# Five wide tiles taken slice by slice with the narrow block, and more split slots, in an NSA and HGRN2 block on eight cores

## The chip, the cores and the metric

The kernel runs on all 8 cores of one Trainium2 chip. Each core owns 128 of the 1024 token rows, computes everything that its rows need, and talks to no other core. The time is the device time of the slowest core, in microseconds (us). PE is the matmul engine, DVE the vector engine, ACT the scalar engine; SP issues the DMA transfers.

## The reference

One layer: a normalised input goes through one wide projection, whose columns feed a sparse attention (NSA, 8 query heads, 2 key heads of 64) and a gated linear recurrence (HGRN2, 4 heads of 128); their outputs go through `w_out`, and an MLP follows. Everything is fp32.

```python
h = rms_norm(x, attn_norm)                       # x: 1024 x 1024
nq, nkc, nvc, nks, nvs, nkw, nvw, ngate, hq, hf, hi, hg = split(h @ w_in)
kc, ks, kw = [rope(rms_norm(k, k_gain)) for k in (nkc, nks, nkw)]   # q alike
kc = silu((blocks(kc) + pe_k) @ w1_k) @ w2_k     # 32 tokens to one key, vc alike
o_cmp = softmax(q kc) vc                         # also ranks blocks of 64 tokens
o_slc = softmax(q ks[top 16 blocks]) vs[top 16 blocks]
o_win = softmax(q kw[last 512]) vw[last 512]
y_nsa = rms_norm(g0 * o_cmp + g1 * o_slc + g2 * o_win)
y_hg = rms_norm(hgrn2(hq, hf, hi)) * silu(hg)
x = x + concat(y_nsa, y_hg) @ w_out
x = x + square(relu(rms_norm(x) @ w_mlp_in)) @ w_mlp_out
```

## The kernel before

Every fp32 product is made from three passes on PE: each operand is split into a high part (a rounded copy) and a low part (the difference), and high x high, low x high and high x low are summed in PSUM (`three_passes`, L1311). For weights ScalarE makes the high part (`split_high`, L731) and DVE the low part (`split_low`, L508). A weight comes as a "pair", two slices of the 1024 contraction rows, 512 KB. Pairs are loaded by SP's queue, in the order of a list, into four raw buffers (`RAW1`; load i waits until pair i - 4 has been split) and split into a ring of five slots of high and low parts (`RING1`); the MLP has a ring of eight (`RING2`) and 14 raw buffers.

The **load stage** computes keys and values. Its contraction runs over eight slices k of the input. While slices arrive, DVE and ScalarE split them into `hT_high` and `hT_low` and sum their squares, and PE takes the *narrow block* (pairs B: window keys and values and the gates, 256 or 280 columns) for five token tiles, 15 matmuls a slice, each tile in a PSUM bank of its own. When all slices are through, PE takes the *wide block* (pairs A: 512 columns of compressed and sliced keys and values) tile by tile, 24 matmuls each (`block_a(t)`, t = 0 to 7, banks by `A_BANKS`). Between these stand the row sums of squares (L1355) and the transposes of the roots into a row (L1366). The normalisation is applied when a tile leaves PSUM (`evac_a`: ScalarE counts `a_act`, DVE `a_dve`).

**Phase 1** follows a list that a planner, `schedule()`, writes for all engines: projection units (`UNITS`: Q, HF, HQ, HI, HG; 24 matmuls each, L1402), put in small portions ("fill") between the transposes of keys and queries ("pre", L1480: vc, kw, kc, ks, q, in this order), the preparation of key rows ("prep", norm and rope on DVE, L986 to L1011: kw, k0, k1, q), the hidden layer of the compression (L1495, whose weights C pass through the same raw buffers), and 16 rounds of scores, transposed probabilities and values. The planner hands out a pair's split when, by its count, the slot's former pair has been used (`free_at`); `flush` puts these splits into the list ahead of the next piece. Unit Q is the first; it waits for `a_act` and `a_dve`, since its PSUM bank held a wide tile.

After the rounds come the output projection (pairs O), the second norm, and the **MLP** (pairs U and D, 64 of them).

Of the kernel before, what the change touches and what calls it, by code (L numbers as in the profile page):

```python
# [3 lines left out]
F32 = mybir.dt.float32  # L4
# [8 lines left out]
NCORES = 8  # L13
# [75 lines left out]
A_BANKS = [7, 6, 0, 1, 2, 3, 4, 7]  # L89
# [26 lines left out]
AFTER_A = list(PAIRS["Q"])[1:] + [PAIRS["HF"][0]]  # L116
# [6 lines left out]
def schedule():  # L123
# [5 lines left out]
    out, pos, split_next = [], [0], [PAIRS["HF"][1]]  # L129
# [159 lines left out]
def program(nc, xT, x_own, w_b, w_main, w_cmp, c_small, c_rope, c_masks, c_tree, out):  # L289
# [15 lines left out]
    last_slot = W1_AT + 8192 * ((N1 - RING1) % RING1)  # L305
    split2_at = [(RAW1_AT, RAW1_AT + 4096), (4096 * OWN, 32768 + 4096 * OWN), (last_slot, last_slot + 4096), (RAW1_AT + 8192, RAW1_AT + 12288)]
    split2_at += [(a, a + 4096) for a in (W1_AT + 8192 * (n % RING1) for n in range(N1 - 4, N1))]
# [94 lines left out]
    hi1, lo1 = ([sem(f"{n}1_done{i}") for i in range(RING1)] for n in ("high", "low"))  # L402
    hi2, lo2 = ([sem(f"{n}2_done{i}") for i in range(RING2)] for n in ("high", "low"))
# [32 lines left out]
    def split_of(n):  # L436

        if n < N1:
            i = n % RING1
            return wh1[i], wl1[i], hi1[i], lo1[i], n // RING1 + 1  # L440
        i, m = (n - N1) % RING2, n - N1
        return wh2[i], wl2[i], hi2[i], lo2[i], m // RING2 + 1

    def wait_split(eng, n):
        _, _, _, lo, count = split_of(n)
        eng.wait_ge(lo, count)
# [33 lines left out]
    def wait_slot(eng, n):  # L480

        if n < N1:
            if n >= RING1:
                wait_used(eng, n - RING1)
        elif n - N1 in (0, 3):
            for k in (0, 1) if n == N1 else (2, 3):
                wait_split(eng, PAIRS["O"][k])
        elif n - N1 == 1:
            eng.wait_ge(proj_full, FULL_BEFORE_UNITS + len(UNITS))
        elif n - N1 < RING2:  # L490
            wait_used(eng, N1 - RING1 + (0 if n - N1 == 2 else n - N1 - 3))
        else:
            wait_used(eng, n - RING2)

    def split_high(eng, copy, n):
        raw, loaded, count = raw_of(n)
        high, _, hi, _, _ = split_of(n)
        eng.wait_ge(loaded, 16 * count)
        wait_slot(eng, n)
        w = width(n)  # L500
        copy(high[:, 0:w], raw[:, 0:w]).then_inc(hi, 1)

    def split_low(eng, n):
        raw, _, _ = raw_of(n)
        high, low, hi, lo, count = split_of(n)
        eng.wait_ge(hi, count)
        w = width(n)
        eng.tensor_tensor(low[:, 0:w], raw[:, 0:w], high[:, 0:w].bitcast(F32), ALU.subtract).then_inc(lo, 1)  # L508
# [133 lines left out]
    def blk(n, c):  # L642

        h, l, _, _, _ = split_of(n)
        return [w[:, c * BW:(c + 1) * BW] for w in (h, l)]

    with nc.Block() as block:

        @block.sync
        def _(sp):  # L650
# [15 lines left out]

            for k in range(KC):
                if k % 2 == 0:
                    load_raw(k // 2)
                if k == 0:  # L670

                    sp.dma_start(xraw[:, k, W0 * P:], xT[k][:, W0 * P:]).then_inc(x_loaded[k], 16)
                    sp.dma_start(xraw[:, k, 0:W0 * P], xT[k][:, 0:W0 * P]).then_inc(x_rest, 16)
                else:
                    sp.dma_start(xraw[:, k, :], xT[k]).then_inc(x_loaded[k], 16)
            sp.dma_start(rope[:, :, :, :].rearrange("p t s c -> p t (s c)"), c_rope).then_inc(r_loaded, 16)
# [11 lines left out]
            for i in range(RAW1, o_first + 1):  # L688
# [41 lines left out]
        def _(act):  # L730
# [11 lines left out]
            for k in range(KC):  # L742
                if k % 2 == 0:
                    split_high(act, copy, PAIRS["B"][k // 2])
                act.wait_ge(x_loaded[k], 16)
                if k == 0:
                    ht_part(k, slice(W0, NT)).then_inc(ht_win_high, 1)
                    act.dma_start(cst[:, KC:], c_small[:, KC:]).then_inc(c_loaded, 16)
                    act.wait_ge(x_rest, 16)
                    ht_part(k, slice(0, W0)).then_inc(ht_high, 1)  # L750
                else:
                    ht_part(k, slice(0, NT)).then_inc(ht_high, 1)
                if k >= 3:
                    act.wait_ge(acc_step, k - 2)
                act.activation((acc if k == 0 else sqx[k % 2])[:], xraw[:, k, :], ACT.Square).then_inc(sq_made, 1)
            for n in PAIRS["A"]:
                split_high(act, copy, n)
            split_high(act, copy, PAIRS["Q"][0])
            wait_root(act, "rows")
            for i in range(NW):  # L760
                act.wait_ge(proj_full, i + 1)
                act.activation(kk[:, KWT + i, :], ps[:, i, 0:P], ACT.Copy, scale=rstd(W0 + i)).then_inc(b_out, 1)
                act.wait_ge(pool_set, 4)
                act.activation(V[:, NT + i, :, 0:DK], ps[:, i, P:2 * P].rearrange("p (g d) -> p g d", g=NG), ACT.Copy,
                               scale=rstd(W0 + i)).then_inc(b_out, 1)
# [26 lines left out]
            for t in range(4):  # L792
                evac_a(t)
            prep("kw")
# [152 lines left out]
        def _(dve):  # L947
# [24 lines left out]
            for n in list(PAIRS["A"]) + [PAIRS["Q"][0]]:  # L972
                split_low(dve, n)
            dve.wait_ge(sums_full, 1)
            roots.mark(dve.tensor_copy(rt[:, 0, 0:NT], ps[:, 5, 0:NT]))
# [331 lines left out]
        def _(pe):  # L1307
# [10 lines left out]
            for k in range(KC):  # L1318
# [4 lines left out]
                h, l, _, _, _ = split_of(n)  # L1323
                for i in range(NW):
                    w = BWID if i == NW - 1 else 2 * P
                    b = [x[:, k % 2 * BWID:k % 2 * BWID + w] for x in (h, l)]
                    ins = three_passes(ps[:, i, 0:w], hT(k, W0 + i), b, k == 0, k == KC - 1)
                    if k == KC - 1:
                        ins.then_inc(proj_full, 1)
                if k % 2 and k < KC - 1:  # L1330
                    ins.then_inc(w_used, 1)

            def block_a(t):
                if t in (2, 3, 4, 5, 6):
                    pe.wait_ge(b_out, 2 * A_BANKS[t] + 2)
                    if A_BANKS[t] == NW - 1:
                        pe.wait_ge(gates_out, 1)
                elif t == 7:
                    pe.wait_ge(a_act, 2)
                    pe.wait_ge(a_dve, 1)  # L1340
                for k in range(KC):
                    n = PAIRS["A"][k // 2]
                    if t == 0 and k % 2 == 0:
                        wait_split(pe, n)
# [5 lines left out]
            block_a(0)  # L1350

            pe.wait_ge(acc_step, KC - 1)
            pe.wait_ge(pool_set, 2)
            for t in range(NT):
                ins = nc.tensor.matmul(ps[:, 5, t:t + 1], acc[:, t * P:(t + 1) * P], ones[:], start=True, stop=True)  # L1355
            ins.then_inc(sums_full, 1)
            block_a(1)
            block_a(2)
            block_a(3)
# [5 lines left out]
            for t in range(NT):  # L1365
                ins = nc.tensor.transpose(ps[:, 5 + t // 4, t % 4 * P:(t % 4 + 1) * P], rstd(t).to_broadcast([P, P]), eye)  # L1366
# [10 lines left out]
            def unit_step(idx, s):  # L1377
# [32 lines left out]
            def scores(r):  # L1410
# [294 lines left out]
```

## Time and profile before

| | us |
|---|---|
| runs of the kernel | 403.39 and 405.08, median 404.23 |
| the profiled execution, slowest core | 403.81 |
| span of core 0, the slowest | 401.9 |
| spans of the eight cores | 397.1 to 401.9 |
| PE busy on core 0 | 374.2 (93%) |
| DVE busy, ScalarE busy | 261.8 (65%), 195.0 (49%) |

The profile is of one execution on core 0, and its times count from the span's start. PE's share of 93% is a mean over the load stage, phase 1 and the MLP.

### The profile page before, as it was taken

To read this page: it belongs to the slowest core of one execution; us is meant where nothing else is said; L and a number is where in the kernel's file an instruction comes from. 1 tells how busy PE (TensorE), PEld (TensorE's weight loads), DVE (VectorE), ACT (ScalarE), POOL (GpSimd) and SP (SyncE) were. 2 spreads that over 40 slices of the span, in tenths; PEclk is the share of its full clock that TensorE was granted. 3 is DMA by queue.
4 is the path that set the end of the run, shared out by engine and by line. 5 is a ranking of instruction groups with operands and counts; after the bars stand their busy time and mean duration, and the time that the engine had idled before them with its cause. 6 is when DMAs were issued, how large, how long until landed. Compare 5 with 4: busy or idle time off the path is not lost.

```text
span 401.9 us, 5329 instructions; the slowest of 8 cores (397.1 to 401.9 us)
## 1 busy us (share of the span) xinstructions
PE 374.2 (93%) x1999; PEld 311.5 (77%) x1999; DVE 261.8 (65%) x480; ACT 195.0 (49%) x284; POOL 6.4 (2%) x16
## 2 busy tenths in 40 slices
PE   2788999997999999998999999999878999999996
PEld 2677888876878787876888988888655888888885
DVE  2896339578563646567545422326697998999982
ACT  5883422572143422254222012325874999999670
POOL 0000000000000000014000000000000000000000
PEclk9999999998999999999999999999989999999999
DMA  7996200291350101014322122232646699999961
GB/s 200 320 322 183 85 0 0 61 257 49 110 205 2 52 0 54 2 52 138 118 104 65 43 106 104 106 104 86 229 155 213 219 321 329 342 347 302 337 262 52
DMA packets 17448, 60.66 MB, mean 151 GB/s; under 512 B 2064, under 2 KB 2320, under 8 KB 17424
## 3 DMA queue, kind: packets, MB, share of 16 engines
q1 hardware_dynamic: 17136, 60.07, 45.0%
q8 instruction: 16, 0.26, 0.3%
q10 hardware_dynamic: 288, 0.26, 0.2%
q14 instruction: 8, 0.07, 0.1%
HBM read 59.80 MB, written 0.52 MB: 150 GB/s over the span
## 4 chain that ended last, share of the span: by engine, by line
PE 73%; DVE 13%; DMA 6%; ACT 4%; issue 3%; SPq 1%; ACTq 0%; DVEq 0%
PE ps L1311 37%; PE ps L1402 19%; PE ps L1455 5%; PE ps L1439 3%; DMA x_raw<-xT 3%; DMA w_raw<-w_main 3%; DVE w_low L508 2%; DVE v_low L508 2%; DVE squares_sum L959 2%; PE ps L1495 2%; PE ps L1534 2%; PE ps L1554 1%; ACT w_high L731 1%; ACT probs L876 1%; PE ps L1625 1%
## 5 line engine op out<-in xcount | busy, mean ns | idle before, releaser
L508 DVE TENSOR_TENSOR v_low<-v_raw,v_high 128x1024 fp32r<-128x1024 f32 x68 | 79.7, 1222 | 4.4 <-ACT v_high L731 4.2
L731 ACT ACTIVATE v_high<-v_raw 128x1024 fp32r<-128x1024 f32 x68 | 68.1, 1054 | 6.5 <-DMA v_raw<-w_main 6.0
L876 ACT ACTIVATE probs<-ps,negmax 128x1024 f32<-128x1024 f32 (+2 forms) x24 | 16.9, 739 | 94.8 <-DVE negmax L1079 94.8
L1311 PE MATMUL ps<-w_high,hT_high 128*128 128x512 f32 (+2 forms) x104 | 38.1, 366 | 13.6 <-DVE hT_low L952 12.0
L508 DVE TENSOR_TENSOR w_low<-w_raw,w_high 128x1024 fp32r<-128x1024 f32 (+1 forms) x32 | 37.0, 1173 | 15.7 <-ACT w_high L731 15.2
L1402 PE MATMUL ps<-w_high,hT_high 128*128 128x512 f32 x88 | 36.5, 415 | 1.7 <-DVE w_low L508 1.7
L731 ACT ACTIVATE w_high<-w_raw 128x1024 fp32r<-128x1024 f32 (+1 forms) x32 | 31.7, 1006 | 11.9 <-DMA w_raw<-w_main 7.9
L1311 PE MATMUL ps<-w_low,hT_high 128*128 128x512 f32 (+2 forms) x104 | 37.0, 356 | 0.0
L1311 PE MATMUL ps<-w_high,hT_low 128*128 128x512 f32 (+2 forms) x104 | 36.9, 355 | 0.0
L1402 PE MATMUL ps<-w_low,hT_high 128*128 128x512 f32 x88 | 36.5, 415 | 0.0
L1402 PE MATMUL ps<-w_high,hT_low 128*128 128x512 f32 x88 | 35.7, 405 | 0.0
L1311 PEld LDWEIGHTS ps<-w_high,hT_high 128*128 128x128 f32 x104 | 20.2, 194 | 17.8 <-issue 11.5
L1079 DVE CUSTOM_DVE_ANT_0 ps<-ps,masks 128x1024 f32<-128x1024 f32 (+2 forms) x24 | 17.9, 774 | 23.2 <-PE ps L1311 23.2
L1311 PE MATMUL ps<-v_high,x1T_high 128*128 128x512 f32 x64 | 26.0, 406 | 1.8 <-DVE x1T_low L1265 1.6
L1455 PEld LDWEIGHTS ps<-v_rows,probs_T 128*128 128x128 f32 x208 | 25.4, 191 | 1.7 <-issue 0.5
L1402 PE MATMUL ps<-hT_low,w_high 128*128 128x512 f32 x64 | 26.6, 416 | 0.0
L1402 PE MATMUL ps<-hT_high,w_high 128*128 128x512 f32 x64 | 26.4, 412 | 0.0
L1402 PE MATMUL ps<-hT_high,w_low 128*128 128x512 f32 x64 | 25.7, 401 | 0.0
L1455 PE MATMUL ps<-v_rows,probs_T 128*128 128x65 f32 x208 | 25.0, 271 | 0.1
L1311 PE MATMUL ps<-v_high,x1T_low 128*128 128x512 f32 x64 | 25.1, 392 | 0.0
L1311 PE MATMUL ps<-v_high,hiddenT_high 128*128 128x512 f32 x64 | 25.0, 391 | 0.0
L1311 PE MATMUL ps<-v_low,x1T_high 128*128 128x512 f32 x64 | 24.9, 390 | 0.0
(214 smaller groups left out, 709.1 us busy)
## 6 DMA issues: line engine op xcount, KB each, us to landing
v_raw<-w_main SPq DMA_DIRECT2D x68, 512.0 KB, 9.7
w_raw<-w_main SPq DMA_DIRECT2D x28, 512.0 KB, 4.9
x_raw<-xT SPq DMA_DIRECT2D x7, 512.0 KB, 12.4
w_raw<-w_cmp SPq DMA_DIRECT2D x4, 512.0 KB, 6.0
w_raw<-w_b SPq DMA_DIRECT2D x4, 280.0 KB, 9.6
x<-x_own SPq DMA_DIRECT2D x1, 512.0 KB, 6.1
out<-x SPq DMA_DIRECT2D x2, 256.0 KB, 2.1
tree_masks<-c_tree SPq DMA_DIRECT2D x1, 448.0 KB, 4.1
```

The costliest lines, as they stand in the source:

```text
L508: eng.tensor_tensor(low[:, 0:w], raw[:, 0:w], high[:, 0:w].bitcast(F32), ALU.subtract).then_inc(lo, 1)
L731: copy = lambda o, i: act.activation(o, i, ACT.Copy)
L876: ins = act.activation(probs[:, c:c + w], SCORES[:, c:c + w], ACT.Exp, bias=negmax[:, 2 * i + n:2 * i + n + 1], scale=-1.0)
L959: dve.tensor_tensor(acc[:], acc[:], sqx[k % 2][:], ALU.add).then_inc(acc_step, 1)
L1079: ins = dve.tensor_tensor_reduce(sv, sv, masks[:, m:m + w], -1.0, 3.0e38, ALU.add, ALU.min, negmax[:, 2 * r + n:2 * r + n + 1])
L1311: ins = nc.tensor.matmul(o, a[i], b[j], start=first and n == 0, stop=last and n == 2, skip_group_check=True)
L1402: ins = nc.tensor.matmul(o, a, b, start=s == 0, stop=s == UNIT_MM - 1, skip_group_check=True)
L1439: ins = nc.tensor.transpose(ps[0:keys, 4, n * P:(n + 1) * P], probs[:, c:c + keys], eye)
L1455: ins = nc.tensor.matmul(ps[:, 6, o:o + DK + 1], pT[0:keys, n // 4, n % 4 * P:(n % 4 + 1) * P], v, start=n == 0 or tiles[n - 1][3] != whic ...
L1495: ins = nc.tensor.matmul(ps[:, HID_BANK[kv], 0:NG * CW - 1], raw1[c % RAW1][:, n % 8 * P:(n % 8 + 1) * P], pairs[:, kv, n % 8, :, :].rearr ...
L1534: ins = nc.tensor.matmul(ps[:, 7, h * P:(h + 1) * P], hk[:, h, :], (qf if i == 0 else hq)[:, h, :], start=True, stop=True, skip_group_chec ...
L1554: ins = nc.tensor.matmul(ps[:, 7, cols], kdT[:, i % 2, cols], vs_[:, i % 2, cols], start=i == 0 and h == 0, stop=i == OWN - 1, skip_group_ ...
```

## The change

In the load stage the loads of A and B alternate, A's splits are made inside the loop over the slices, and PE takes in every slice first the five narrow tiles, then the first five (`FIRST_A`) of the eight wide tiles. For that the narrow tiles share banks 0 to 2, two to a bank, and the wide ones have banks 3 to 7, 2, 0, 1. The row sums move into the last slice, the transposes of the roots behind tile 5. Unit Q, whose bank 0 now belongs to tile 6, waits for counts 14 and 7 of `a_act` and `a_dve` in place of 6 and 3. The split of Q2 goes behind the copies of the roots on DVE. The rings get seven and ten slots; waits on a slot's own semaphores become waits on one running count of high parts and one of low parts. The MLP's ten slots lie in memory that phase 1 leaves free at other times than before. The arithmetic is the same.

```diff
-RING1, RAW1 = 5, 4
-RING2, RAW2 = 8, 14
-RAW_ORDER = [("B", p) for p in range(4)] + [("A", p) for p in range(4)] + [("Q", p) for p in range(4)] \
+RING1, RAW1 = 7, 4
+RING2, RAW2 = 10, 14
+RAW_ORDER = [(kind, p) for p in range(4) for kind in "BA"] + [("Q", p) for p in range(4)] \
...
-A_BANKS = [7, 6, 0, 1, 2, 3, 4, 7]
+A_BANKS = [3, 4, 5, 6, 7, 2, 0, 1]
+FIRST_A = 5
+B_AT = [(0, 0), (0, 256), (1, 0), (1, 256), (2, 0)]
+B_ENDS = [NW - 1] + list(range(NW - 1))
+SUMS_AT = (2, 288)
+def slot1(n):
+    if n in PAIRS["B"]:
+        return 4 + n % 2
+    return n - PAIRS["A"][0] if n in PAIRS["A"] else (6, 4, 5, 0, 1, 2, 3)[(n - PAIRS["Q"][0]) % RING1]
...
-AFTER_A = list(PAIRS["Q"])[1:] + [PAIRS["HF"][0]]
+AFTER_A = [PAIRS["Q"][3]] + list(PAIRS["HF"])[0:2]
...
-    out, pos, split_next = [], [0], [PAIRS["HF"][1]]
+    out, pos, split_next = [], [0], [PAIRS["HF"][2]]
...
+                if k % 2 == 0:
+                    split_low(dve, PAIRS["A"][k // 2])
...
-                if t == 3:
-                    for half in range(2):
-                        dve.wait_ge(R_full, half + 1)
-                        dve.tensor_copy(R[:, half * BW:(half + 1) * BW], ps[:, 5 + half, :]).then_inc(R_out, 1)
+            for half in range(2):
+                dve.wait_ge(R_full, half + 1)
+                dve.tensor_copy(R[:, half * BW:(half + 1) * BW], ps[:, 3 + half, :]).then_inc(R_out, 1)
+            split_low(dve, PAIRS["Q"][2])
...
+                n = PAIRS["A"][k // 2]
+                if k % 2 == 0:
+                    wait_split(pe, n)
+                for t in range(FIRST_A):
+                    ins = three_passes(ps[:, A_BANKS[t], :], hT(k, t), blk(n, k % 2), k == 0, k == KC - 1)
...
-            block_a(0)
-            block_a(1)
-            block_a(2)
-            block_a(3)
+            block_a(FIRST_A)
...
-            for t in range(4, NT):
+            for t in range(FIRST_A + 1, NT):
                 block_a(t)
...
-                        pe.wait_ge(a_act, 2 * (3 + idx))
-                        pe.wait_ge(a_dve, 3 + idx)
+                        pe.wait_ge(a_act, 2 * (FIRST_A + 2 + idx))
+                        pe.wait_ge(a_dve, FIRST_A + 2 + idx)
```

PE in the load stage, at the end of the first slice: the numbered parts `w_high_0`, `w_low_0` are slots. Before:

```order
L1311 MATMUL ps<-w_high_0_51,hT_high_49 128x280
L1311 MATMUL ps<-w_low_0_56,hT_high_49 128x280
L1311 MATMUL ps<-w_high_0_51,hT_low_50 128x280
L1311 MATMUL ps<-w_high_0_51,hT_high_49 128x256
L1311 MATMUL ps<-w_low_0_56,hT_high_49 128x256
```

After:

```order
L1333 MATMUL ps<-w_high_4_55,hT_high_49 128x280
L1333 MATMUL ps<-w_low_4_62,hT_high_49 128x280
L1333 MATMUL ps<-w_high_4_55,hT_low_50 128x280
L1333 MATMUL ps<-w_high_0_51,hT_high_49 128x512
L1333 MATMUL ps<-w_low_0_58,hT_high_49 128x512
```

Behind the last narrow tile (280 columns) the next slice's narrow tiles followed; now the wide tiles of the same slice stand between.

DVE behind the first four evacuations of wide tiles (`vc_rows`), where the roots are copied into a row and the narrow keys' preparation begins. Before:

```order
L986 TENSOR_SCALAR vc_rows<-ps,roots 128x128 x4
L1045 COPY row_roots<-ps 128x512 x2
L1052 TENSOR_TENSOR q_rope<-rope,constants 128x16 x2
L1054 TENSOR_TENSOR rope<-rope,constants 128x21x16
L1057 TENSOR_TENSOR rope<-rope,constants 128x21x8 x2
L995 TENSOR_REDUCE roots<-head_squares 128x10
```

After:

```order
L1008 TENSOR_SCALAR vc_rows<-ps,roots 128x128 x4
L1066 COPY row_roots<-ps 128x512 x2
L523 TENSOR_TENSOR w_low_63<-w_raw_67,w_high_56 128x1024
L1074 TENSOR_TENSOR q_rope<-rope,constants 128x16 x2
L1076 TENSOR_TENSOR rope<-rope,constants 128x21x16
L1079 TENSOR_TENSOR rope<-rope,constants 128x21x8 x2
L1017 TENSOR_REDUCE roots<-head_squares 128x10
```

The low part of pair Q2 has come in between the copies and the rope tables.

DVE behind the hidden layer, up to the low parts of the sliced keys (`kT_low`) and the queries (`qT_low`). Before:

```order
L1130 SCALAR_TENSOR_TENSOR cmp_hidden_114<-cmp_sigmoid_115,cmp_hidden_114 128x2x63
L508 TENSOR_TENSOR w_low_1_57<-w_raw_0_61,w_high_1_52 128x1024
L508 TENSOR_TENSOR w_low_2_58<-w_raw_1_62,w_high_2_53 128x1024
L1122 SCALAR_TENSOR_TENSOR kT_low_109<-ps,constants_153,kT_high_108 128x512 x2
L1135 TENSOR_TENSOR cmp_kT_low_151<-ps,cmp_kT_high_150 64x64 x2
L1122 SCALAR_TENSOR_TENSOR qT_low_111<-ps,constants_153,qT_high_110 128x512
```

After:

```order
L1152 SCALAR_TENSOR_TENSOR cmp_hidden_122<-cmp_sigmoid_123,cmp_hidden_122 128x2x63
L523 TENSOR_TENSOR w_low_4_62<-w_raw_0_65,w_high_4_55 128x1024
L523 TENSOR_TENSOR w_low_5_63<-w_raw_1_66,w_high_5_56 128x1024
L523 TENSOR_TENSOR w_low_0_58<-w_raw_2_67,w_high_0_51 128x1024
L523 TENSOR_TENSOR w_low_1_59<-w_raw_3_68,w_high_1_52 128x1024
L1144 SCALAR_TENSOR_TENSOR kT_low_117<-ps,constants_161,kT_high_116 128x512 x2
L1157 TENSOR_TENSOR cmp_kT_low_159<-ps,cmp_kT_high_158 64x64 x2
L1144 SCALAR_TENSOR_TENSOR qT_low_119<-ps,constants_161,qT_high_118 128x512
```

Two splits (HQ0, HQ1) stood ahead of the keys' low parts; now four do (HQ0 to HQ3), from the raw buffers 0 to 3.

## Rows read from the trace of the kernel before

**Rows 1.** Stretches: us, engines' busy time, granted TensorE clock, DMA share, GB/s; last: core 5.

```profile
20.00:30.00 10.00, 8.08 (x60) 7.45 (x60) 9.90 (x10) 8.30 (x9) 0.00 (x0) 1.00 0.97 325
340.00:360.00 20.00, 20.00 (x96) 16.52 (x95) 19.21 (x23) 19.12 (x25) 0.00 (x0) 1.00 1.00 344
...
core 5: us, PE busy (x) PEld busy (x) DVE busy (x) ACT busy (x) POOL busy (x), PEclk, DMA share, GB/s
94.00:102.00 8.00, 6.20 (x42) 5.69 (x43) 6.76 (x22) 2.51 (x5) 0.00 (x0) 1.00 0.00 0
```

**Rows 2.** What PE waited for: us in total, times, longest.

```profile
PE ps L1311 <- DVE hT_low L952: 12.0, 7, 7.8
...
PE ps L1402 <- DVE w_low L508: 1.7, 1, 1.7
```

**Rows 3.** PE in time, load stage: start, us, instruction, xcount, idle before, releaser.

```profile
10.93 0.41 PE L1311 MATMUL ps<-w_high,hT_low 128*128 128x280 f32 x1
...
14.74 0.36 PE L1311 MATMUL ps<-w_high,hT_high 128*128 128x256 f32 x1 [1.23 <-DVE hT_low L952]
...
16.50 0.28 PE L1311 MATMUL ps<-w_high,hT_low 128*128 128x280 f32 x1
17.48 0.39 PE L1311 MATMUL ps<-w_high,hT_high 128*128 128x256 f32 x1 [0.70 <-DVE hT_low L952]
...
55.49 1.03 PE L1366 MATMUL ps<-constants,roots 128*128 128x128 f32 x8
...
78.17 0.39 PE L1402 MATMUL ps<-w_high,hT_high 128*128 128x512 f32 x1
```

**Rows 4.** The chain that ended last, its load stage: start, us, what.

```profile
37.50 1.68 PE ps L1355 x16
...
56.52 20.46 PE ps L1311 x90
```

**Rows 5.** DVE in time, from the copies of the roots to the second key preparation.

```profile
56.79 1.28 DVE L1045 COPY row_roots<-ps 128x512 f32<-128x512 f32 x2
...
59.30 0.82 DVE L995 TENSOR_REDUCE roots<-head_squares 128x10 f32<-128x640 f32 x1
...
64.77 1.21 DVE L995 TENSOR_REDUCE roots<-head_squares 128x16 f32<-128x1024 f32 x1
...
71.12 0.35 DVE L986 TENSOR_SCALAR vc_rows<-ps,roots 128x128 f32<-128x128 f32 x1
...
75.44 5.31 DVE L508 TENSOR_TENSOR w_low<-w_raw,w_high 128x1024 fp32r<-128x1024 f32 x4 [1.32 <-ACT w_high L731]
...
82.80 1.72 DVE L1117 COPY cmp_pairs<-ps 64x256 f32<-64x256 f32 x4
...
89.63 1.22 DVE L995 TENSOR_REDUCE roots<-head_squares 128x16 f32<-128x1024 f32 x1 [0.19 <-ACT head_squares L790]
```

**Rows 6.** PE in time, from the narrow keys' transposes to the queries'.

```profile
85.51 0.71 PE L1480 MATMUL ps<-constants,k_rows 128*128 128x128 f32 x5
...
96.11 1.57 PE L1480 MATMUL ps<-constants,k_rows 128*128 128x128 f32 x8 [2.15 <-DVE k_rows L1011]
...
98.76 0.63 PE L1402 MATMUL ps<-hT_high,w_high 128*128 128x512 f32 x1
99.19 0.63 PE L1402 MATMUL ps<-hT_low,w_high 128*128 128x512 f32 x1
...
101.60 7.31 PE L1495 MATMUL ps<-cmp_pairs,w_raw 128*128 128x131 f32 x64
...
114.69 0.63 PE L1480 MATMUL ps<-constants,q_rows 128*128 128x128 f32 x4
```

**Rows 7.** The raw weight buffers, 60 to 130 us.

```profile
DMA to landing us min/median/max: 3.8/5.2/6.6
```

**Rows 8.** SP's queue, loads HQ0 to HQ3: start, us, issues.

```profile
105.37 0.81 SPq L665 DMA_DIRECT2D w_raw<-w_main  x2
...
108.94 0.80 SPq L665 DMA_DIRECT2D w_raw<-w_main  x2
```

**Rows 9.** ScalarE in time: high parts of HQ1 and of O1.

```profile
110.95 1.06 ACT L731 ACTIVATE w_high<-w_raw 128x1024 fp32r<-128x1024 f32 x1 [0.23 <-DMA w_raw<-w_main]
...
281.50 1.06 ACT L731 ACTIVATE w_high<-w_raw 128x1024 fp32r<-128x1024 f32 x1 [2.41 <-DMA w_raw<-w_main]
```

**Rows 10.** DVE in time: low part of O3.

```profile
288.69 1.22 DVE L508 TENSOR_TENSOR w_low<-w_raw,w_high 128x1024 fp32r<-128x1024 f32 x1 [2.10 <-ACT w_high L731]
```

More of the change, by code:

```diff
@@ L88 @@
 ROUNDS = 2 * NH
-A_BANKS = [7, 6, 0, 1, 2, 3, 4, 7]
+A_BANKS = [3, 4, 5, 6, 7, 2, 0, 1]
[7 more added lines that the diff above has]
+    return n - PAIRS["A"][0] if n in PAIRS["A"] else (6, 4, 5, 0, 1, 2, 3)[(n - PAIRS["Q"][0]) % RING1]
+SPLIT_ORDER = [PAIRS[kind][p] for p in range(4) for kind in "BA"] + list(range(PAIRS["Q"][0], N1))
+BEFORE1 = [max((m for m in range(n) if slot1(m) == slot1(n)), default=None) for n in range(N1)]
 def unit_pairs(idx):
@@ L401, in program @@
     raw_loaded, raw2_loaded = ([sem(f"{n}_loaded{i}") for i in range(c)] for n, c in (("raw", RAW1), ("raw2", RAW2)))
-    hi1, lo1 = ([sem(f"{n}1_done{i}") for i in range(RING1)] for n in ("high", "low"))
-    hi2, lo2 = ([sem(f"{n}2_done{i}") for i in range(RING2)] for n in ("high", "low"))
+    split_high_done, split_low_done = sem("high_parts_done"), sem("low_parts_done")
     w_used, proj_full = sem("w_used"), sem("proj_full")
@@ L482, in wait_slot @@
         if n < N1:
[L483 to L486, printed above, removed]
+            if BEFORE1[n] is not None:
+                wait_used(eng, BEFORE1[n])
+        elif n - N1 < 3:
+            wait_used(eng, n - 7)
+        elif n - N1 < 5:
+            for k in (0, 1) if n - N1 == 3 else (2, 3):
                 wait_split(eng, PAIRS["O"][k])
-        elif n - N1 == 1:
+        elif n - N1 == 5:
             eng.wait_ge(proj_full, FULL_BEFORE_UNITS + len(UNITS))
         elif n - N1 < RING2:
-            wait_used(eng, N1 - RING1 + (0 if n - N1 == 2 else n - N1 - 3))
+            wait_used(eng, n - RING2)
         else:
@@ L496, in split_high @@
         raw, loaded, count = raw_of(n)
-        high, _, hi, _, _ = split_of(n)
+        high, _, _ = split_of(n)
         eng.wait_ge(loaded, 16 * count)
@@ L500, in split_high @@
         w = width(n)
-        copy(high[:, 0:w], raw[:, 0:w]).then_inc(hi, 1)
+        copy(high[:, 0:w], raw[:, 0:w]).then_inc(split_high_done, 1)
     def split_low(eng, n):
         raw, _, _ = raw_of(n)
-        high, low, hi, lo, count = split_of(n)
-        eng.wait_ge(hi, count)
+        high, low, count = split_of(n)
+        eng.wait_ge(split_high_done, count)
         w = width(n)
-        eng.tensor_tensor(low[:, 0:w], raw[:, 0:w], high[:, 0:w].bitcast(F32), ALU.subtract).then_inc(lo, 1)
+        eng.tensor_tensor(low[:, 0:w], raw[:, 0:w], high[:, 0:w].bitcast(F32), ALU.subtract).then_inc(split_low_done, 1)
     def root_cols(which):
@@ L687, in _ @@
             o_first = RAW_ORDER.index(("O", 0))
-            for i in range(RAW1, o_first + 1):
+            for i in range(KC, o_first + 1):
                 load_raw(i)
@@ L793, in _ @@
                 evac_a(t)
+            split_high(act, copy, PAIRS["Q"][2])
             prep("kw")
@@ L971, in _ @@
             add_squares(KC - 1)
-            for n in list(PAIRS["A"]) + [PAIRS["Q"][0]]:
-                split_low(dve, n)
+            split_low(dve, PAIRS["Q"][0])
+            split_low(dve, PAIRS["Q"][1])
             dve.wait_ge(sums_full, 1)
-            roots.mark(dve.tensor_copy(rt[:, 0, 0:NT], ps[:, 5, 0:NT]))
+            roots.mark(dve.tensor_copy(rt[:, 0, 0:NT], ps[:, SUMS_AT[0], SUMS_AT[1]:SUMS_AT[1] + NT]))
             roots.wait(dve)
@@ L1322, in _ @@
                 pe.wait_ge(*((ht_low, k + 1) if k else (ht_win_low, 1)))
-                h, l, _, _, _ = split_of(n)
-                for i in range(NW):
+                h, l, _ = split_of(n)
+                for i in range(NW) if k < KC - 1 else B_ENDS:
                     w = BWID if i == NW - 1 else 2 * P
                     b = [x[:, k % 2 * BWID:k % 2 * BWID + w] for x in (h, l)]
-                    ins = three_passes(ps[:, i, 0:w], hT(k, W0 + i), b, k == 0, k == KC - 1)
+                    bank, c = B_AT[i]
+                    ins = three_passes(ps[:, bank, c:c + w], hT(k, W0 + i), b, k == 0 and c == 0, k == KC - 1)
@@ L1328, in _ @@
                     if k == KC - 1:
                         ins.then_inc(proj_full, 1)
+                        if i == NW - 1:
+                            pe.wait_ge(acc_step, KC - 1)
+                            pe.wait_ge(pool_set, 2)
+                            bank, c = SUMS_AT
+                            for t in range(NT):
+                                ins = nc.tensor.matmul(ps[:, bank, c + t:c + t + 1], acc[:, t * P:(t + 1) * P], ones[:], start=True, stop=True,
+                                                       skip_group_check=True)
+                            ins.then_inc(sums_full, 1)
```

73 lines of the change are left out of this document (35 added, 38 removed).

## The prediction

> **What bounds the kernel now.** I read the table of the span in stretches first, then what PE waited for, then PE, DVE and ScalarE in order of time. PE is the engine that sets the end: in the MLP it is busy for 20.00 of 20.00 us while the loads run at 344 GB/s [rows 1], and the gaps that are left lie ahead of it. The reader should see two things in the list of PE's waits: the largest, 12.0 us in 7 pieces, is for the low halves of the normalised input (hT_low), and a single wait of 1.7 us is for a weight's low half in phase 1 [rows 2]. Of the 12.0 us, 7.8 pass before the first matmul and can't be touched by an edit behind it; the other 4.2 lie between the narrow slices. There DVE is busy for 9.90 of 10.00 us and PE only for 8.08 [rows 1]: a slice begins every 2.75 us (14.74, 17.48) and is done at 16.6, so 1.88 us of PE work is paced by DVE [rows 3].
>
> **The load stage after the change.** Each slice now has its 15 narrow matmuls, 1.88 us [rows 3], and 15 wide ones. Ninety wide ones take 20.46 us [rows 4], 0.227 each, so 3.41 us; a slice is 5.25 to 5.3 us of PE work (I take 1.83 + 3.41 = 5.24, since the 0.05 us at a slice's first matmul goes with its wait). Does anything else need longer? DVE spent 2.75 us a slice, and gets half a 1.22 us split more: 3.4. ScalarE spent 8.30 of 10.00 us [rows 1], 2.3 a slice, and gets half of 1.06: 2.8. The loads are 8 x 512 KB of x, 4 x 280 KB and 4 x 512 KB, 7.4 MB, 23 us at 325 GB/s [rows 1], done before 30 us, where PE needs the last slice at 46. So PE is the bound. The narrow part of slice 0 still ends at 11.2 (its last matmul starts at 10.93 [rows 3], and one takes 0.23 there): then 3.4 us of its wide part, about 0.3 for two products still at the lower clock, 7 x 5.24 = 36.7, and 1.68 for the row sums, which now stand in the last slice [rows 4]: 53.3. Then tile 5 (24 x 0.227 = 5.45), 0.85 for the root transposes (1.03 less the overlap with the matmul behind) [rows 3], tiles 6 and 7 (10.9): PE is free for the first projection unit Q at **70.5, where before it started at 78.17** [rows 3]: 7.7 us earlier. The root calculation, a dozen DVE instructions of 0.17 us, and ScalarE's evacuations run under tiles 5 to 7.
>
> **The wait that takes most of it back.** Q writes bank 0, which tile 6 now uses, so it waits for tile 6's evacuations (7 of DVE's count, where it was 3). These are queued on DVE behind two key preparations. From the root copies DVE needs: the copies 1.2 [rows 5], the split of Q2 that was moved in behind them 1.15, the rope tables 1.3 (58.0 to 59.30), the narrow keys' preparation with the evacuation of tile 4 behind it 5.47 (59.30 to 64.77), the first key preparation 6.35 (64.77 to 71.12), and 0.27 and 0.3 for the evacuations of tiles 5 and 6 [rows 5]: 16.05 us. The transposes start at 58.7 and the first copy at 59.3, so Q starts at 75.4: **4.9 us of idle PE**. An idle PE has a second price: after the 2.15 us wait at 96.11 its products came every 0.43 us (98.76, 99.19) in place of 0.227 [rows 6], the 1.2 GHz level in place of 2.4, for some nine products. I charge 1.85 us of that (9 x 0.2). Nothing of it, if the clock holds; that is the lower bound.
>
> Behind Q stand the splits of Q3, HF0 and HF1 (3 x 1.15, before they were four in 5.31 [rows 5]) and tile 7's evacuation: 79.15, so the vc transposes go at 79.75. HF3's load now is issued only after Q3's split (76.5), because the four raw buffers and the order of SP's queue stand as before. The quickest load of this stretch took 3.8 us from issue to landing, the median 5.2, the slowest 6.6 [rows 7]; HF3 is first in an empty queue, so I take 3.8, landing at 80.3. Its two splits stand ahead of the vc copies: 81.4, 82.6, copies 1.7 [rows 5] to 84.3. Then the narrow keys (PE, ScalarE, 1.0 of DVE), and the second key preparation runs from 86.6 (before: 89.63 [rows 5]) for the 6.4 us of the first, to 93.0. PE's own work between the narrow keys' transposes and kc's is 96.11 - 85.51 - 2.15 = 8.45 us [rows 6], so it comes there at 92.75. The kc transposes start at 93.1 in place of 96.11 with an idle of 0.4, not 2.15, so no clock is lost there: from them to the hidden layer it took 5.49 us, of which 1.7 was the clock's (six products at 0.2, and the transposes before them). The hidden layer starts at 96.9 in place of 101.60 [rows 6]: **4.7 us early**.
>
> **The stall that the extra slots bring.** With seven slots the planner hands out four splits (HQ0 to HQ3) between the hidden layer and the slice keys' kT parts; with five it handed out two. HQ2 and HQ3 sit in raw buffers that the hidden layer's weights held: in the trace SP issues this pair at 108.94, 7.34 us after the hidden layer's start [rows 6, 8], and the second of the pair 0.47 later. HQ1, second of the pair issued at 105.37, was taken by ScalarE at 110.95 after a wait for its load, 5.1 us after its issue [rows 8, 9]. So HQ3 lands at 7.34 + 0.47 + 5.1 = 12.9 after the start; its high half takes 1.06, its low 1.15, kT_low 1.35: the q transposes come at 16.45 after the start, where they came at 13.09 (101.60 to 114.69 [rows 6]). **3.4 us of stall**, and 1.85 for the clock; from the least and the longest landing [rows 7] 2.1 to 4.9. Queued behind these splits on DVE are kT_low, the compressed keys and qT_low, and PE's first scores wait for all of them. At round 0 the lead of 4.7 is thus used up: 4.7 - 3.4 - 1.85 = -0.5.
>
> A rule stands beside that landing: the Trainium skill, "DMA: Bandwidth & Descriptors", section "Anatomy of one DMA — SWDGE (gpsimd) path", has a fit for another queue than this, about 2.0 us and the bytes at 436 GB/s. By it, as an estimate, a 512 KB load takes 3.2 us and the second of two 4.4, the stall would be 1.1 us shorter and the sum as much lower. The trace disagrees, with 3.8 as its least [rows 7].
>
> **The rounds and the end.** HI3's split comes a position earlier in the rounds, so its wait of 1.7 us goes [rows 2]; the next thing on PE is the following unit, its pair split earlier too: -1.7. At phase 1's end ScalarE waited 2.41 us for O1's load [rows 9] and DVE 2.10 us for O3's high half [rows 10]; with two more slots only O3 is left, where O1 stood, and the chain to the second norm is DVE's. What of 2.1 comes through isn't to be read from before: 0.5 to 2.0, I take -1.6, nearest to the row. In the MLP PE is full [rows 1], so two more slots buy slack and no time: 0. The renamed semaphores count in the order that each engine runs in and cost nothing.
>
> **The sum**: +0.5 - 1.7 - 1.6 = -2.8 on a profiled execution of 403.81 us (span 401.9): 401.0. The median of the runs shown is 404.23, 0.42 above it: **401.4**. The best end, a stall of 2.1 and no clock lost in either place (1.3 + 3.7), gives 396.4; the worst is the slower rival with the least gain at the end (1.1 more), 407.
>
> **Rivals.**
> - *Faster, 396.2 to 399.5*: the clock holds through one or both waits, or HQ3 lands early. For: core 5's PE was busy for only 6.20 of 8.00 us in the stretch where core 0's clock fell, and kept 1.00 [rows 1]. Against: the waits here are longer than 2.15 us. Two times 1.85 gives 397.7.
> - *Slower, 404 to 407*: HF3's load. If it lands 6.6 us after its issue and not 3.8, the vc copies, the second key preparation and the kc transposes move 2.8 us; the 0.4 us of idle becomes 3.2 and the clock falls as it did at 2.15 (1.7): 401.4 + 2.8 + 1.7 = 405.9. It decides from an idle of about 2.15, a landing of 5.6: there both prices come together and 401.4 becomes 404.9. For: the median of 5.2 lies near it. Against: those loads stood behind others.
> - *The gain is kept, 393*: Q's wait is covered because the key preparations on DVE start sooner than I have them; 404.23 - 7.7 - 1.7 - 1.6. Against: they need R, which needs the roots, which need the last slice.
> - *The change doesn't do what it says, 404*: the slices stay paced by loads or by DVE at over 5.24 us, and PE comes to Q no earlier. Against: 3.4 us of DVE a slice.
>
> **How the numbers follow.** Forecast (399.5 to 403.5) 0.47, faster 0.20, slower 0.20, kept 0.07, nothing 0.06. From 397.0 to 405.8 lie the forecast, two thirds of the faster case, two thirds of the slower and the last: 0.8. A measurement of this kernel can tell about 2% (8 us) from no change. Faster than 396.1: the kept case and a sliver of the faster one, 0.08; slower than 412.3: two stalls longer than any row shows, 0.03; within 0.89.
>
> **What the changed profile would show.** Slices of 5.2 us from 15 to 53 with a full PE; Q's first matmul near 75.4 after an idle of 4.9 that ends with DVE's evacuation; the hidden layer at 96.9; an idle near 3.4 ahead of the q transposes with HQ3's split as its cause; no wait at HI3; the first scores within 1 us of where they stood. I am wrong if Q starts before 72, if the four splits don't stand ahead of kT_low in time, or if the stretch from round 1 to the end moves by over 4 us.

## The result, and the profile after the change

The changed kernel is **slower**: a median of 411.6 us (11 runs) against 405.35 us (10 runs), a ratio of **1.0126** (95% interval 1.0085 to 1.0168) in place of the forecast gain of 0.7%. That is less than the 2% that the prediction calls tellable, but the interval lies above 1. Two single executions far above the others, 445 and 455 us, are in the two medians and are left out of the ratio, which is therefore not their quotient.

The spans of the eight cores in the profiled execution (core, us, granted clock) show the first thing that the prediction didn't see:

```profile
core 0: 400.4 us, clock 0.987
core 1: 406.0 us, clock 0.982
core 2: 409.3 us, clock 0.978
...
core 7: 406.3 us, clock 0.987
```

Core 0, on which the forecast was worked out, is 1.5 us *faster* than before (401.9); it was the slowest of the eight and is now the quickest. The time is that of the slowest core, here core 2. But these two places are chance: which core is slowest changes from execution to execution. Over 59 executions of the kernel before and 11 of the changed one, core 0's span was 399.9 and 404.3 us in the mean, that of all eight cores 400.2 and 404.1, that of the slowest core 403.2 and 409.0. So core 0 loses as much as the others, about two thirds of the loss are on every core, and the rest is a wider spread between them.

PE in order of time on core 0 answers to [rows 3, 6]:

```profile
75.92 0.58 PE L1427 MATMUL ps<-w_high,hT_high 128*128 128x512 f32 x1 [4.88 <-issue]
76.30 0.63 PE L1427 MATMUL ps<-w_low,hT_high 128*128 128x512 f32 x1
76.73 0.63 PE L1427 MATMUL ps<-w_high,hT_low 128*128 128x512 f32 x1
...
93.48 1.06 PE L1506 MATMUL ps<-constants,k_rows 128*128 128x128 f32 x8 [0.60 <-DVE k_rows L1033]
...
97.36 7.31 PE L1521 MATMUL ps<-cmp_pairs,w_raw 128*128 128x131 f32 x64
...
114.05 1.09 PE L1506 MATMUL ps<-constants,q_rows 128*128 128x128 f32 x4 [3.51 <-issue]
```

Unit Q starts at 75.92 after 4.88 us of idle (forecast: 75.4 and 4.9), its products come every 0.43 us, the kc transposes wait 0.60, the hidden layer starts at 97.36 (96.9), the query transposes wait 3.51 (3.4). The profile names "issue" where it found no releaser; that the first of the two is DVE's evacuation of tile 6 is read from DVE on the same core, whose two evacuations end as Q starts:

```profile
75.21 0.61 DVE L1008 TENSOR_SCALAR vc_rows<-ps,roots 128x128 f32<-128x128 f32 x2
```

On core 2 the same list of waits (us in total, times, longest) reads otherwise:

```profile
PE ps L1506 <- issue: 6.4, 1, 6.4
PE ps L1427 <- issue: 4.9, 1, 4.9
PE ps L1593 <- DVE hgrn_state L1250: 2.2, 1, 2.2
...
PE ps L1333 <- DVE w_low L523: 1.3, 1, 1.3
```

4.9 us at Q on both, but 6.4 ahead of the queries, 2.2 for the last state, and a wait of 1.3 for the first wide weight. The other waits of [rows 2] moved as forecast: that for HI3's low part is gone.

To compare eight cores I took from PE's order of time, on each core, the starts of a few steps, and their mean over the eight (us):

| mean of eight cores | Q starts | hidden layer | to queries' transposes | to first scores | rounds, to last scores | to second norm | to the end | last matmul ends |
|---|---|---|---|---|---|---|---|---|
| before | 77.9 | 99.3 | 13.4 | 2.4 | 151.6 | 36.8 | 92.9 | 396.3 |
| before, core 0 alone | 78.2 | 101.6 | 13.1 | 2.4 | 151.6 | 37.3 | 92.7 | 398.7 |
| after | 77.1 | 99.2 | 17.3 | 4.0 | 150.4 | 37.3 | 93.0 | 401.1 |
| after, core 0 alone | 75.9 | 97.4 | 16.7 | 3.8 | 150.3 | 35.5 | 93.5 | 397.2 |

The mean ends 4.8 us later, near the measured 1.26%. Nothing is won up to the hidden layer (0.1 us, where core 0 shows 4.2); 3.9 and 1.6 us are lost around the query transposes, 0.5 in the tail; 1.2 is won in the rounds.

### The profile page after: what moved, and what is told of

Its sections match the earlier page's. It is cut to its first block, busy times and chain, and to the rows that moved or that the text cites. A ratio compares the mean times of both kernels' runs of the same rounds, so it can differ in the third digit from the quotient of the medians.

```text
span 409.3 us, 5327 instructions; the slowest of 8 cores (400.4 to 409.3 us)
## 1 busy us (share of the span) xinstructions
PE 378.7 (93%) x1999; PEld 315.4 (77%) x1999; DVE 261.2 (64%) x480; ACT 194.2 (47%) x284; POOL 6.4 (2%) x16
## 4 chain that ended last, share of the span: by engine, by line
PE 79%; DVE 9%; DMA 5%; issue 4%; ACT 2%; SPq 0%; ACTq 0%
PE ps L1333 41%; PE ps L1427 21%; DMA w_raw<-w_main 5%; PE ps L1481 5%; PE ps L1465 3%; DVE w_low L523 2%; PE ps L1521 2%; PE ps L1560 2%; DVE v_low L523 1%; PE ps L1580 1%; PE ps L1506 1%; PE ps L1651 1%; PE ps L1570 1%; ACT probs L896 1%; ACT w_high L747 1%
## 5 line engine op out<-in xcount | busy, mean ns | idle before, releaser
L1427 PE MATMUL ps<-w_high,hT_high 128*128 128x512 f32 x88 | 37.8, 430 | 4.9 <-issue 4.9
L1427 PE MATMUL ps<-w_low,hT_high 128*128 128x512 f32 x88 | 37.7, 428 | 0.0
L1427 PE MATMUL ps<-w_high,hT_low 128*128 128x512 f32 x88 | 36.9, 420 | 0.0
L1333 PEld LDWEIGHTS ps<-w_high,hT_high 128*128 128x128 f32 x104 | 20.8, 200 | 11.2 <-issue 6.9
L1427 PEld LDWEIGHTS ps<-w_high,hT_high 128*128 128x128 f32 x88 | 17.4, 198 | 10.0 <-issue 7.1
```

What stands on the lines that cost most here:

```text
L1333: ins = nc.tensor.matmul(o, a[i], b[j], start=first and n == 0, stop=last and n == 2, skip_group_check=True)
L1427: ins = nc.tensor.matmul(o, a, b, start=s == 0, stop=s == UNIT_MM - 1, skip_group_check=True)
```

## The experiments

Theory A: the change's own waits cost it the time: the early splits of HQ2 and HQ3, the wait at Q, the wait for A0, and O3's split in the tail. Rivals stand with each run. All ratios are against the kernel before.

| run | ratio | 95% interval | mean end of the last matmul |
|---|---|---|---|
| changed kernel | 1.0126 | 1.0085 to 1.0168 | 401.1 |
| e1, HQ2 and HQ3 later | 0.9951 | 0.9917 to 0.9986 | 397.7 |
| e2, DVE's order | 1.0077 | 1.0044 to 1.0110 | 398.6 |
| e3, A0 in halves | 1.0083 | 1.0047 to 1.0119 | 399.9 |
| e4, e1 to e3 together | 0.9897 | 0.9847 to 0.9948 | 394.4 |
| e5, O3 later | 1.0071 | 1.0039 to 1.0103 | 399.3 |
| e6, splits as for five slots | 0.9984 | 0.9958 to 1.0010 | 396.1 |
| e7, e4 and O3 later | 0.9852 | 0.9824 to 0.9879 | 392.1 |
| e8, e7 and HF2, HF3 later | 0.9703 | 0.9674 to 0.9731 | 386.3 |
| e9, e8 with splits as for five slots | 0.9776 | 0.9729 to 0.9824 | 389.2 |
| e10, e8 with eight MLP slots | 0.9720 | 0.9684 to 0.9755 | 387.0 |

**e1: two splits ahead of the keys, not four.**

Of the planner's loop only the changed condition is shown:

```diff
-(N1 if hidden_done[0] else PAIRS["HQ"][0])
+(N1 if q_done[0] else PAIRS["HQ"][2] if hidden_done[0] else PAIRS["HQ"][0])
+    q_done[0] = True          # behind out.append(("pre", "q"))
```

> Edit: the planner keeps the splits of HQ2 and HQ3 back until the query transposes are in its list, so that two splits stand ahead of the sliced keys' low parts, as before the change; all else as in the changed kernel. Theory A (the loss is the stall at the query transposes, 2.8 to 6.4 us over the cores, set by the landing of HQ3 on the unluckiest core, and the clock that it costs): the query transposes come about 13.1 us after the hidden layer's start on every core, the idle ahead of them is under 0.5 us, the spread between the cores shrinks, and the time falls by 5 to 8 us, to a ratio of 0.993 to 1.000 against the kernel before. Rival B (the time is lost after round 0, by loads that the two extra slots bring forward): the stall goes but the time stays within 2 us of the changed kernel's, a ratio of 1.008 to 1.014.

The largest single effect: 1.75% of the time comes back, and the kernel is no longer slower than before (0.9951). In the changed kernel on core 2 ScalarE waits 2.40 us for HQ3's load, and PE 6.40 us behind it; the third line is the landing of the weight loads from 90 us on, of which the 8.1 is HQ3's:

```profile
116.62 1.06 ACT L747 ACTIVATE w_high<-w_raw 128x1024 fp32r<-128x1024 f32 x1 [2.40 <-DMA w_raw<-w_main]
```

```profile
120.36 1.08 PE L1506 MATMUL ps<-constants,q_rows 128*128 128x128 f32 x4 [6.40 <-issue]
```

```profile
DMA to landing us min/median/max: 4.2/5.3/8.1
```

The stall follows that one load on all eight cores: HQ3 took 4.6 to 8.1 us from issue to landing, and the idle ahead of the queries (2.8 to 6.4) is on each core its landing less 1.7. The same row of e1, on core 5:

```profile
114.20 0.63 PE L1507 MATMUL ps<-constants,q_rows 128*128 128x128 f32 x4 [0.50 <-issue]
```

On all cores the queries' transposes come 13.0 to 14.6 us after the hidden layer's start (16.0 to 19.6 in the changed kernel); the idle ahead of them is 0 to 1.4 us, not under 0.5 on every core as A had it. And from there to the first scores it takes 2.4 us again, not 4.0: the clock came back with the stall. The rounds are as long as before (151.5), since the two late splits make PE wait 1.1 us, on core 1 2.0, for the probabilities of round 0. Rival B is out.

**e2: DVE's order around the key preparations.**

```diff
+            (rope tables here, ahead of dve.wait_ge(sums_full, 1))
...
             for t in range(4):
                 evac_a(t)
+            split_low(dve, PAIRS["Q"][2])
+            prep("kw")
             (copies of the roots)
-            split_low(dve, PAIRS["Q"][2])
-            (rope tables)
-            prep("kw")
             for t in range(4, NT - 1):
                 evac_a(t)
-                if t == 4:
-                    prep("k0")
+            prep("k0")
+            evac_a(NT - 1)
             for n in AFTER_A:
                 split_low(dve, n)
-            evac_a(NT - 1)
```

> Edit: on DVE the rope tables are made before the row sums are waited for, Q2's low part before the roots' copies, those copies behind the narrow keys' preparation, and tiles 5, 6 and 7 are evacuated directly ahead of and behind the first key preparation; the splits of Q3, HF0 and HF1 come last. Theory A (PE's 4.9 us ahead of unit Q is a wait for DVE's count of tile 6 and nothing else): that idle falls under 0.5 us and Q starts at 71 on core 0 in place of 75.9, no lower clock follows there; the second key preparation ends some 3 us earlier, and the hidden layer starts at 94 in place of 97.4; the stall at the query transposes stays at 3 to 6 us. Ratio 0.999 to 1.006. Rival C (DVE is the bound of the whole stretch, so that the idle only moves to the vc or kc transposes): Q starts early, but the hidden layer's start moves by under 1.5 us, and the ratio stays at 1.009 to 1.014.

Both theories are half right. Q starts at 71.4 in the mean (77.1) with no idle, and the hidden layer at 96.9 (99.2). But most of the idle turned up again ahead of the narrow keys' transposes, 4.0 to 5.1 us over the cores, here on core 7:

```profile
82.92 1.30 PE L1506 MATMUL ps<-constants,k_rows 128*128 128x128 f32 x5 [4.20 <-issue]
```

```profile
73.98 4.62 DVE L523 TENSOR_TENSOR w_low<-w_raw,w_high 128x1024 fp32r<-128x1024 f32 x4
79.95 1.23 DVE L523 TENSOR_TENSOR w_low<-w_raw,w_high 128x1024 fp32r<-128x1024 f32 x1 [1.34 <-ACT w_high L747]
81.09 1.72 DVE L1139 COPY cmp_pairs<-ps 64x256 f32<-64x256 f32 x4
```

On DVE five splits, the last of them waiting for HF3, stand ahead of the copies of vc; the narrow keys go when these are done (82.8). The time, 1.0077, lies just above A's range and below C's. e8 takes these splits away.

**e3: A0 in two halves.** ScalarE and DVE split the first 512 columns of A0 first and count them on a semaphore of their own; PE waits for that half in slice 0 and for the other in slice 1.

> Edit: the first wide pair A0 is split in two halves, so that the wide products of slice 0 wait for half of its low part alone. Theory A (on the cores on which the wait of 0.9 to 1.3 us for A0's low part is longer than on core 0 the wide products of slice 0 run at the lower clock, 0.43 us in place of 0.227, and the load stage ends 2 us later): the wait falls by 0.5 to 1.2 us, the transposes of the roots start at about 59 on all cores in place of 59.1 to 61.2, and the time falls by 1.5 to 3 us: ratio 1.005 to 1.009. Rival D (the lower clock there has nothing to do with the wait): the transposes still start at 60 to 61 on most cores and the ratio stays at 1.011 to 1.014.

In the changed kernel the first wide products wait for A0's low part, on core 0 and then on core 2:

```profile
11.59 0.50 PE L1333 MATMUL ps<-w_high,hT_high 128*128 128x512 f32 x1 [0.88 <-DVE w_low L523]
11.93 0.39 PE L1333 MATMUL ps<-w_low,hT_high 128*128 128x512 f32 x1
12.16 0.39 PE L1333 MATMUL ps<-w_high,hT_low 128*128 128x512 f32 x1
```

```profile
11.82 0.79 PE L1333 MATMUL ps<-w_high,hT_high 128*128 128x512 f32 x1 [1.31 <-DVE w_low L523]
12.41 0.63 PE L1333 MATMUL ps<-w_low,hT_high 128*128 128x512 f32 x1
12.84 0.63 PE L1333 MATMUL ps<-w_high,hT_low 128*128 128x512 f32 x1
```

Up to this wait the narrow products of every core run at 1.2 GHz (0.21 us each for 256 columns). Behind it core 0 is at 2.4 GHz and core 2 stays at 1.2 for nine products; on five of the eight cores it is six to eleven. The root transposes come at 59.1 on core 0 and 61.2 on core 2. The length of the wait alone doesn't decide: core 1 waits 0.6 and has eleven slow products behind it, core 6 waits 0.9 and has none. The Trainium skill, "TensorE: Matmul & The Clock Gate", Part 1, section "What's actually happening", says that the number of slow matmuls at a kernel's start varies from run to run of one kernel. The cores here differ in that way: from the start on, three have 15 and the others 21 to 26.

With A0 in halves the wait is under 0.1 us on six cores (0.8 and 1.0 on the other two), and the transposes come at 59.0 in the mean, against 60.3; in the five runs without this edit that mean is 59.5 to 60.6, in the six with it 58.4 to 59.0. The eight cores of the changed kernel and of the ten runs together give 88 cases. In the 48 with a wait under 0.5 us at most five slow wide products follow; in the 40 with a longer one it is none in 20 and six to thirteen in 20. So the wait and the lower clock belong together, and rival D is out, though on core 1 of e3 (wait 1.0, ten slow products) the edit didn't help. The effect on the time, 0.4%, is of the size that A expects, but the two intervals overlap.

**e4: the three together.**

> The three edits together. If the three losses of theory A add up: Q at 71, hidden layer at 93 to 94, no stall at the query transposes, first scores at 110 on all cores (117.1 on core 0 before the change), ratio 0.975 to 0.985. If what is freed is lost again at a later wait (the first key position that DVE can't serve, or the weights' splits in the rounds), the first scores come before 112 but the ratio is 0.99 or above.

0.9897: better than before, short of what the sum asked for, and just under the other theory's 0.99. The hidden layer starts at 96.5 in the mean, not at 93 to 94, since the idle sits at the narrow keys as in e2; the first scores come at 112.3.

**e5: O3's split later.** One entry of the planner's list moves behind own_out.

```diff
+    o3 = ("split", PAIRS["O"][3])
+    out.remove(o3)
+    out.insert(out.index(("out_roots", 0)), o3)
```

> Edit: the changed kernel with one split moved: O3's goes behind own_out, ahead of out_roots, where it stood before the change. Theory A (part of the loss is that O3's low part now stands on DVE ahead of the evacuation of the last HGRN2 state, and that its load, issued only when HG3 has been split at the end of the rounds, lands late on some cores): PE's wait for that state, 1.1 to 2.4 us over the cores in the changed kernel, falls under 0.8 us, the stretch from the last scores to the second norm's matmul falls from 35.5 to 38.4 us to 35 to 36.5, and the time falls by 1 to 2.5 us: ratio 1.006 to 1.010. Rival E (the state is late because of the loads' contention itself, wherever O3's split stands): the wait or one as long behind it stays, ratio 1.011 to 1.014.

In the changed kernel, core 7, DVE waits for O3's high part and evacuates the last state behind it; PE waits for that:

```profile
286.42 1.23 DVE L523 TENSOR_TENSOR w_low<-w_raw,w_high 128x1024 fp32r<-128x1024 f32 x1 [1.48 <-ACT w_high L747]
287.56 0.68 DVE L1250 TENSOR_SCALAR hgrn_state<-ps 128x512 f32<-128x512 f32 x1
```

```profile
288.30 0.49 PE L1593 MATMUL ps<-hgrn_v_own,hgrn_A 128*128 128x128 f32 x2 [2.36 <-DVE hgrn_state L1250]
```

In e5 on the same core the state goes at once, and O3 waits where nobody stands behind it:

```profile
284.92 0.68 DVE L1253 TENSOR_SCALAR hgrn_state<-ps 128x512 f32<-128x512 f32 x1
...
289.94 1.23 DVE L526 TENSOR_TENSOR w_low<-w_raw,w_high 128x1024 fp32r<-128x1024 f32 x1 [2.54 <-ACT w_high L750]
```

From the last scores to the second norm it is 35.2 to 35.3 us on every core (35.5 to 38.4 in the changed kernel, 36.3 to 37.3 before), and PE's wait for the state, 1.1 to 2.4 us over the cores in the changed kernel, is gone on all eight. So rival E is out. The time falls by 0.55%, within A's range, though the two intervals overlap.

**e6: the splits where five slots had them.** In `free_at`, `old = n - 5`.

> Edit: the changed kernel with its seven slots, but the planner hands out splits as if there were five, so that HF2 to O3 are split where they were before the change; the load stage is the changed one. Theory A: what is left of the change is the load stage with its wait at Q (4.9 us) and its clock, so the hidden layer starts 0 to 4 us earlier than before, the query transposes come 13.1 us after it, the wait of 1.7 us for HI3's low part is back, the tail is that of before: ratio 0.993 to 1.000. If instead the load stage alone is slower than before (its lower clock on most cores, and the wait at Q, eat more than its 7.7 us): 1.002 to 1.008.

0.9984, no change that can be told: the load stage, with its wait at Q, is worth nothing, and the whole loss came with the earlier splits. On core 0 the wait at Q stands, and that for HI3's low part is back:

```profile
PE ps L1427 <- issue: 4.9, 1, 4.9
...
PE ps L1427 <- DVE w_low L523: 1.7, 1, 1.7
```

In the mean Q starts at 77.0 and the hidden layer at 99.4, as before the change; the rounds and the tail are nearly those of before (151.6 and 36.4, against 151.6 and 36.8).

**e7 and e8: all edits, then HF2 and HF3 later.** e7 is e4 with e5's edit; e8 holds HF2's split until the copies of vc and HF3's until the second key preparation.

```diff
-PAIRS["HQ"][2] if hidden_done[0] else PAIRS["HQ"][0])
+PAIRS["HQ"][2] if hidden_done[0] else PAIRS["HF"][hf_to[0]] if hf_to[0] < 4 else PAIRS["HQ"][0])
+    hf_to[0] = 3              # behind out.append(("pre", "vc")), 2 before
+    hf_to[0] = 4              # behind out.append(("prep", "k1"))
```

> The three edits of e4 and O3's split behind own_out. Theory A: the wait for the last state, 1.3 us on core 0 and 3.7 on core 6 of e4, falls under 0.8 on all cores: 1.5 to 3 us less than e4, ratio 0.982 to 0.987. Rival E: ratio 0.988 to 0.992.

> e7 with two more splits moved: HF2 behind the vc transposes' copies, HF3 behind the second key preparation, so that DVE's copies for vc no longer stand behind a load that lands at 77. Theory A (in e2 and e4 the 4.9 us of idle moved to the narrow keys' transposes because these copies waited for HF3's load): the idle of 3.9 us there goes, the second key preparation ends at 85 in place of 90.6, the kc transposes start at 86 in place of 91.4, the hidden layer at 90 in place of 95.3, unless its weights, which pass through the same raw buffers behind HF3, land later than that (then 91 to 93). Ratio 0.970 to 0.978. Rival C (DVE itself is the bound of this stretch): the hidden layer starts at 94 or later, ratio as e7's.

Both fall into A's ranges: 0.9852, and **0.9703, 12 us faster than the kernel before**. In e8 PE's waits on core 0 are:

```profile
PE ps L1355 <- DVE hT_low L986: 7.0, 1, 7.0
PE ps L1355 <- DVE yT_low L1301: 2.1, 1, 2.1
PE ps L1355 <- DVE x1T_low L1309: 1.8, 2, 1.4
PE ps L1490 <- ACT probs L910: 1.7, 2, 1.2
PE ps L1531 <- DVE k_rows L1070: 0.6, 1, 0.6
...
PE ps L1531 <- issue: 0.5, 1, 0.5
```

There is no wait at Q, and at the narrow keys 0.5 us is left (the last line); the second key preparation is waited for 0.6 us; the hidden layer starts at 91.0 in the mean, 8.2 us earlier than before. The cores are together, too:

```profile
core 0: 387.9 us, clock 0.996
...
core 7: 390.4 us, clock 0.999
```

**e9 and e10: what the extra slots bring in e8.**

> Edit: e8 with the planner handing out splits as if phase 1 had five slots (HQ2, HQ3 and all later ones where they stood before the change), seven slots in memory. It shows what the two extra slots of phase 1 bring once nothing stands behind their splits. Theory A: the wait of 1.7 us for HI3's low part comes back and nothing else: 1 to 2.5 us more than e8, ratio 0.973 to 0.977. Rival: the extra slots bring nothing (the unit behind HI3 waits instead), ratio within 0.002 of e8.

> Edit: e8 with eight slots for the MLP's pairs in place of ten. It shows what the two extra slots of the MLP bring. Theory A (the MLP is bound by PE, so they bring slack alone): ratio within 0.002 of e8, PE's stretch from the second norm's first matmul to its last within 0.3 us of 92.6. Rival (the splits of the MLP run ahead of PE only because of the ten): 1.5 us or more above e8, with new waits of PE for v_low.

Phase 1's two slots bring about 0.7% (0.9776 against 0.9703, just above A's range; the two intervals touch), in another place than expected. The rounds are 151.6 without them and 151.4 with them: without them PE waits 1.7 us for HI3's low part, with them as long for probabilities. The tail is 37.0 against 35.2. The MLP's two bring nothing that can be told (0.9720 against 0.9703); the stretch is 93.1 against 92.7, 0.5 above the 92.6 that A named.

## Why the prediction was wrong, step by step

In the mean of the eight cores the terms went from forecast to measured as follows (us, less is better): the lead at the hidden layer -4.7 to -0.1, the stall at the queries +3.4 to +3.9, its clock +1.85 to +1.6, the rounds -1.7 to -1.2, the tail -1.6 to +0.5, the MLP 0 to +0.1. The sum of -2.8 became +4.8.

**The load stage and the wait at Q.** The mechanism was right, and its size on core 0: Q at 75.9 (75.4), idle 4.88 (4.9), low clock for some eight products. What failed is the step "the hidden layer starts at 96.9 in place of 101.60: 4.7 us early". On core 0 it was 4.2. But of the 101.60, 1.6 us were the clock after the kc wait [rows 6] and 2.15 the wait itself, and core 0 was the only one that lost the clock there; the other seven started the hidden layer at 97.8 to 99.8. In the mean the gain was 0.1 us. Half of what is missing, 2.3 us, is core 0's late start before the change (101.6 against a mean of 99.3): the slowest core's worst place was taken for the kernel's. The other half is the later start after it (99.2 against 96.9), and 1.7 of that stood already at Q (77.1 against 75.4), from the wait of the next paragraph. e6 shows the same in the time: the stage by itself is worth nothing.

**A wait that I did not price.** "About 0.3 for two products still at the lower clock" in slice 0: the wide part waited 0.6 to 1.6 us for A0's low part, and five of eight cores then ran six to eleven products at 1.2 GHz and came to the root transposes 1.7 to 2.1 us after core 0. I had A0's split done in time, without working out its landing. e3 shows the same in the trace; in the time it agrees in direction.

**The stall at the queries** was right in place and cause, and e1 confirms both, but not in size. I took the landing of HQ1 on one core (5.1 us) for HQ3; on core 0 HQ3 took 5.2, and the stall came out as forecast, but over eight cores the stall was 2.8 to 6.4, and HQ3 took up to 8.1 us. The time takes the worst of eight. The fit of the Trainium skill that the prediction weighs ("DMA: Bandwidth & Descriptors", "Anatomy of one DMA — SWDGE (gpsimd) path") gives 3.2 us for such a load, as an estimate; the quickest load of this stretch on any core took 3.2, the cores' medians were 4.7 to 5.3: here it is the best case. (The 3.8 that the prediction holds against it was the least of core 0; on the other cores it was 3.1 to 3.7 before the change.) The clock behind it, forecast at 1.85, cost 1.6.

**The rounds**: forecast -1.7, measured -1.2; HI3's wait is gone as forecast.

**The tail had the wrong sign.** Forecast -1.6, measured +0.5 in the mean, -1.8 on core 0. "Only O3 is left, where O1 stood" was read from the order and was right; what I did not ask is who stands behind that split (the last state's evacuation) and that O3's load starts only when HG3 is split, after the rounds. e5 shows that it is the place: with the split moved behind own_out, the tail is 1.1 to 2.1 us shorter than before, 1.5 in the mean.

**The MLP**: 0, as forecast (93.0 against 92.9; e10).

**The rivals.** The slower rival had the right sign and the wrong cause: HF3's load was not late for the kc transposes (0.6 us of wait on every core). The likeliest case missed the time because three terms were taken from the one core whose trace stood on the page. The faster end was also summed wrongly: "Two times 1.85" takes the clock off in two places, but the sum of 401.4 holds it once, at the queries. Behind Q it is the second key preparation that sets the time by the prediction's own account, and so it was: the kc transposes waited 0.6 us on every core, whether six or eleven slow products stood behind Q. The range reached to 405.8, and its upper end was built from one late load; four terms each had a bad end, on different cores.

## What to carry to other kernels

Where a program runs on several cores and the time is the slowest one's, work the sum out on several of them: a stall that only the slowest core of one profile has before is no gain for the others, the next execution has another slowest core, and a landing time counts at the worst of all. When slots are added, list for each split that comes earlier what stands behind it on its engine, and when its load can be issued; a slot that is free early only moves the wait from the split to whatever is queued behind it, and here the position of two pairs was worth 1.75%. An idle that is taken away shows its true worth only when the next one behind it is gone too: e2 alone gave 0.5%, and the same order with the splits out of its way took the hidden layer 8 us forward.

## What the runs showed of the hardware that was not expected

Loads of one size (512 KB) in one stretch took 3.2 to 8.1 us from issue to landing, with the cores' medians at 4.7 to 5.3. TensorE's clock after a wait differed between cores that run the same program: in slice 0, after a wait of 0.6 us eleven products ran at 1.2 GHz on core 1 and after 1.3 us nine on core 2, after 0.9 us none on core 0; and after the 4.9 us at Q all of core 2's eleven products ahead of the vc transposes, and eight on core 0.
